# Normalising attention probabilities on ScalarE, with a new order of VectorE's work in a head pair

### What does this kernel compute?

```python
# sparse attention, per block of 128 queries (8 heads of 64, 2 key heads)
_, idx = lax.top_k(score, topk)
logits = einsum('bqcgd,bqncd->bqcgn', qg, k_sel) * (SA_HEAD_DIM ** -0.5)
p = jax.nn.softmax(logits, axis=-1)
o = einsum('bqcgn,bqncd->bqcgd', p, v_sel)
...
# RWKV token shift, on the columns of the same projection
prev = concatenate([shift_prev[:, None, :], P[:, :-1]], axis=1)
X = P + (prev - P) * rwkv_mu
```

### What was edited?

In a head pair VectorE now takes the two reciprocals first, then the token shift of tiles copied in the step before, the copy of tiles that ended late, all top-k rounds, the copy of tiles that ended early in the pair's fill, and the logits of the next pair. The multiplication of the probabilities by the reciprocal sums is an activation with a scale operand on ScalarE, after the pair's exponentials; ScalarE's `filled` (the scaled copies `d_t`) stands after these.

```diff
--- before.py
+++ after.py
@@ -151,6 +151,14 @@
     return first, first + FILL_STEP[b]
 
 
+def pair_done(run):
+
+
+    first, end = fill_range(run // 8, run % 8)[0], fill_range(run // 8, run % 8 + 1)[1]
+    tiles = list(done(first, end))
+    return tiles, sum(1 for t in tiles if (t + 1) * KT - first <= 4 and run < 30)
+
+
 def mid_range(step):
 
     first = sum(MID_FILL[:step])
@@ -427,7 +435,7 @@
         sa_v, sa_wraw, sa_pe, sa_act = sem("sa_v"), sem("sa_wraw"), sem("sa_pe"), sem("sa_act")
         ix_keys, sa_wi, kd_ready = sem("ix_keys"), sem("sa_wi"), sem("kd_ready")
         ix_pe, ix_act, ix_dve = sem("ix_pe"), sem("ix_act"), sem("ix_dve")
-        at_scores, at_logits, at_exp, at_probs = sem("at_scores"), sem("at_logits"), sem("at_exp"), sem("at_probs")
+        at_scores, at_logits, at_exp, at_sums, at_probs = sem("at_scores"), sem("at_logits"), sem("at_exp"), sem("at_sums"), sem("at_probs")
         at_turned, at_values = sem("at_turned"), sem("at_values")
         at_turned_sb, at_out = sem("at_turned_sb"), sem("at_out")
 
@@ -1516,7 +1524,17 @@
                     op(ysa[rows, h // 2, t0:t0 + n], (turned if b < 4 else turned_sample)[half][rows, 0:n],
                        ACT.Copy).then_inc(at_out, 1)
 
+                def probs(run):
+
+                    b, half = run // 8, run % 2
+                    n, keys = (P, (b + 1) * P) if b < 4 else (C, T)
+                    act.wait_ge(at_sums, l * 40 + (run + 1))
+                    op(prob[0:n, half, 0:keys], prob[0:n, half, 0:keys], ACT.Copy,
+                       scale=stat[0:n, half, 3:4]).then_inc(at_probs, 1)
+
                 exps(0, 1)
+                probs(0)
+                probs(1)
                 waiting = [0]
                 ended = [[], []]
                 for run in range(0, 32, 2):
@@ -1526,11 +1544,14 @@
                         out_head(run - 1)
                     turned_head(run)
                     turned_head(run + 1)
-                    filled(waiting)
-                    waiting = list(done(fill_range(b, h)[0], fill_range(b, h + 1)[1]))
                     if run < 30:
                         for r in (run + 2, run + 3):
                             exps(r // 8, r % 8)
+                        for r in (run + 2, run + 3):
+                            probs(r)
+                    tiles, early = pair_done(run)
+                    filled(waiting + tiles[:early])
+                    waiting = tiles[early:]
                 out_head(30)
                 for run in range(31, 40):
                     b, h = run // 8, run % 8
@@ -1540,6 +1561,8 @@
                             exps((run + 1) // 8, (run + 1) % 8)
                     if run > 32:
                         out_head(run - 1)
+                    if 31 < run < 39:
+                        probs(run + 1)
                     if run == 32:
                         filled(waiting)
                     if b == 4:
@@ -1549,6 +1572,7 @@
                     if run == 31:
                         out_head(31)
                         exps(4, 0)
+                        probs(32)
                 out_head(39)
 
 
@@ -2081,36 +2105,35 @@
                     b, half = run // 8, run % 2
                     n, keys = (P, (b + 1) * P) if b < 4 else (C, T)
                     dve.wait_ge(at_exp, l * 40 + (run + 1))
-                    v.reciprocal(stat[0:n, half, 3:4], stat[0:n, half, 2:3])
-                    settle()
-                    v.tensor_scalar(prob[0:n, half, 0:keys], prob[0:n, half, 0:keys], stat[0:n, half, 3:4], None,
-                                    ALU.mult).then_inc(at_probs, 1)
+                    v.reciprocal(stat[0:n, half, 3:4], stat[0:n, half, 2:3]).then_inc(at_sums, 1)
 
                 def rounds_beside(run):
 
                     for rounds in STEP_ROUNDS.get(run, ()):
                         topk(*rounds)
 
-                arrived = [0]
+
+
+                shifting, late = [], [0]
                 logits(0, 1)
                 for run in range(0, 32, 2):
-                    b, h = run // 8, run % 8
+                    normalised(run)
+                    normalised(run + 1)
                     if run == 2:
                         rope(l, 15, s_raw, s_tcos, s_trot, s_cos, s_sin, ysa[:, 3, :])
                         settle()
-
+                    token_shift(shifting)
+                    shift_raws(late)
                     rounds_beside(run)
-                    normalised(run)
-                    normalised(run + 1)
-                    shift_raws(arrived)
                     rounds_beside(run + 1)
-                    token_shift(arrived)
-                    arrived = list(done(fill_range(b, h)[0], fill_range(b, h + 1)[1]))
+                    tiles, early = pair_done(run)
+                    shift_raws(tiles[:early])
+                    shifting, late = late + tiles[:early], tiles[early:]
                     if run < 30:
                         for r in (run + 2, run + 3):
                             logits(r // 8, r % 8)
-                assert all(t >= N_RW for t in arrived)
-                shift_raws(arrived)
+                assert all(t >= N_RW for t in shifting + late)
+                shift_raws(late)
                 logits(4, 0)
 
                 ended = []
```

### What does the profiler show before the change?

How to read it: one execution, slowest core, us unless ns; L and a number is a source line. 1 busy time by engine, 2 the same in 40 slices (tenths; PEclk the granted TensorE clock), 3 DMA queues, 4 the chain that set the end, 5 groups by cost and what they waited for, 6 DMA issues and landing times.

```text
span 2566.7 us, 62432 instructions
## 1 busy us (share of the span) xinstructions
PE 2481.8 (97%) x24614; PEld 2351.5 (92%) x24614; DVE 1221.2 (48%) x2248; ACT 588.8 (23%) x1155; POOL 1344.2 (52%) x1780
## 2 busy tenths in 40 slices
PE   8998999999989999999999989999999899999998
PEld 7997888899979999999999978888999799999998
DVE  5357886544465322121443578856544653121224
ACT  4122233322232211011230223233221422010112
POOL 7634443512137766666775445434222477666665
PEclk9999999999999999999999999999999999999999
DMA  5212112311144222222242221223111442222221
GB/s 207 92 38 90 58 59 97 116 40 41 42 166 152 82 89 83 82 82 82 82 151 71 68 77 58 72 80 115 41 36 61 173 138 83 83 83 82 82 82 70
DMA packets 67690, 223.78 MB, mean 87 GB/s; under 512 B 8736, under 2 KB 9632, under 8 KB 66432
## 3 DMA queue, kind: packets, MB, share of 16 engines
q1 hardware_dynamic: 44496, 159.08, 18.5%
q10 hardware_dynamic: 22960, 61.34, 6.9%
HBM read 190.25 MB, written 29.03 MB: 85 GB/s over the span
## 4 chain that ended last, share of the span: by engine, by line
PE 85%; DVE 7%; DVEq 4%; issue 2%; ACT 1%; DMA 1%; ACTq 1%; POOL 0%; SPq 0%
PE dense L559 70%; PE mix L559 13%; DVEq L1675 3%; DVE region_b L1949 1%; DVE region_b L2069 1%; DVE region_b L1981 1%; PE mix L984 1%; POOL w_lo L546 0%; DVE region_b L2086 0%; DMA region_b<-region_b 0%; ACT in_hi L1137 0%; DVE x L1951 0%; DVE x L1967 0%; ACT region_b L1137 0%; DVE region_b L2055 0%
## 5 line engine op out<-in xcount | busy, mean ns | idle before, releaser
L542 POOL TENSOR_SCALAR w_hi<-w_raw 128x512 fp32r<-128x512 f32 x592 | 381.7, 663 | 1177.0 <-PE dense L559 928.9
L546 POOL TENSOR_TENSOR w_lo<-w_raw,w_hi 128x256 fp32r<-128x256 f32 x1184 | 962.5, 844 | 24.7
L559 PE MATMUL dense<-in_hi,w_hi 128*128 128x288 f32 x2432 | 680.0, 294 | 16.2 <-DVE in_lo L2181 15.3
L559 PE MATMUL dense<-act_hi,w_hi 128*128 128x288 f32 x2272 | 677.1, 309 | 17.5 <-POOL w_lo L546 12.6
L559 PE MATMUL dense<-in_lo,w_hi 128*128 128x288 f32 x2432 | 679.1, 295 | 0.0
L559 PE MATMUL dense<-act_lo,w_hi 128*128 128x288 f32 x2272 | 652.4, 298 | 0.0
L559 PE MATMUL dense<-act_hi,w_lo 128*128 128x288 f32 x2272 | 538.7, 298 | 0.0
L559 PE MATMUL dense<-in_hi,w_lo 128*128 128x288 f32 x2432 | 522.9, 297 | 0.0
L559 PEld LDWEIGHTS dense<-in_hi,w_hi 128*128 128x128 f32 x2432 | 459.1, 189 | 18.5 <-DVE in_lo L2181 16.8
L559 PEld LDWEIGHTS dense<-act_hi,w_hi 128*128 128x128 f32 x2272 | 436.1, 192 | 35.5 <-DVE act_lo L1693 11.1
L559 PEld LDWEIGHTS dense<-in_lo,w_hi 128*128 128x128 f32 x2432 | 459.4, 189 | 0.0
(11 more groups left out here) (201 smaller groups left out, 2513.8 us busy)
## 6 DMA issues: line engine op xcount, KB each, us to landing
w_raw<-in_stream SPq DMA_DIRECT2D x296, 512.0 KB, 3.3
region_b<-gate_scratch ACTq DMA_DIRECT2D x48, 288.0 KB, 2.9
gate_scratch<-region_b ACTq DMA_DIRECT2D x36, 288.0 KB, 2.2
x_scratch<-x ACTq DMA_DIRECT2D x2, 2304.0 KB, 13.2
y_scratch<-y_mix ACTq DMA_DIRECT2D x2, 2304.0 KB, 7.5
x<-x_scratch ACTq DMA_DIRECT2D x2, 2304.0 KB, 10.1
y_mix<-y_scratch ACTq DMA_DIRECT2D x2, 2304.0 KB, 9.0
gate_scratch<-region_a ACTq DMA_DIRECT2D x12, 288.0 KB, 2.4
```

The costliest lines, as they stand in the source:

```text
L542: hi = nc.gpsimd.tensor_scalar(w_hi[:, v, c], w_raw[:, s, c], 1.0, 1.0, ALU.mult, ALU.mult)
L546: lo = nc.gpsimd.tensor_tensor(w_lo[:, v, c], w_raw[:, s, c], w_hi[:, v, c].bitcast(F32), ALU.subtract)
L559: return nc.tensor.matmul(out, lhsT, rhs, start=start, stop=stop, skip_group_check=True)
```

### How fast was the old version?

| | |
|---|---|
| time, median of 3 runs | 2569.2 us (2565.81 to 2570.72) |
| profiled execution, its own time | 2568.46 us |
| its span in the trace | 2566.7 us |
| busy: PE (TensorE matmul) | 2481.8 us, 97% |
| busy: DVE (VectorE) | 1221.2 us, 48% |
| busy: ACT (ScalarE) | 588.8 us, 23% |
| busy: POOL (GpSimd) | 1344.2 us, 52% |
| chain that ended last: PE, DVE, DVEq | 85%, 7%, 4% of the span |
| chain, costliest VectorE lines | L1675 (drain) 3%, L1949 (top-k) 1%, L2069 (token shift) 1%, L1981 (logits) 1% |

### What was expected?

VectorE was taken to bound ten of sixteen head pairs, TensorE the rest. Nine pairs about 1.4 us longer make 12.6 us a layer, 25 in two, trimmed to 22 us: 2591 us, range 2566 to 2612 at 8 in 10.

### Did it help?

Run time went up by 0.99%.

The changed kernel took 2593.97 us (median, 2589.23 to 2599.68) against 2569.96 us for the kernel before in the same series: 24.0 us slower, a ratio of 1.0099 with a 95% interval of 1.0085 to 1.0113. The profiled execution took 2589.23 us; its span of 2587.1 us is 20.4 us longer than that of the trace before. TensorE's mean granted clock was 0.982 in both traces, so the clock doesn't explain the difference between them.

What follows compares the result with a forecast made beforehand.

Steps and rivals of the forecast that it cites:

- VectorE bounds most of the loop: Attention loop: VectorE's own sequence sets the pace in ten of sixteen head pairs, each about 11 us; after that TensorE's matmuls.
- a token shift 2.4 us after VectorE is free: Head of a pair: token shift waits for exponentials, ScalarE's multiplications and scaled copy, until about 320.1 against 317.64.
- nine steps in the stretch up to 347 us: Attention loop, about 239 to 347 us: nine pairs a layer with a token shift, each about 1.4 us longer.
- little behind it: Blocks beyond 347 us: bound by TensorE, so they should move little.
- 12.6 us a layer: Attention loop: nine pairs about 1.4 us longer add 12.6 us in each layer, 25 us in two.
- The other side: Both layers' loops: waits hidden, only 0.7 us saved in each of ten pairs counts, about 2555 us; faster by over 0.2%: 0.17.

Runs made afterwards that it cites:

- run 19: Not a follow-up kernel: the second head of the third block's second pair in the attention loop; its logits stand at 342.69 us before, 348.68 us after.

### Why was the prediction right?

- **The cause.** The change makes the kernel 24.0 us slower because VectorE, which sets the pace of the attention loop, now waits for ScalarE at the head of its steps: for the exponentials (9.5 us in the first layer's loop) and, behind two multiplications and the scaled copy, at the token shift (16.2 us, where it had been 2.1). The second wait is the main cause: with the token shift moved behind half of the top-k rounds, and the other engines' lists untouched, the kernel took 2571.95 us against 2568.19 us for the kernel before, though its waits for the exponentials were still 11.1 us. With only the multiplications taken out of that wait, and VectorE's list untouched, it took 2578.72 us against 2566.55 us.

- **The pace.** The step that VectorE bounds most of the loop held: the loop grew by 12.4 us in the first layer and 12.2 us in the second. The kernel's forecast was 2591 us; it took 2593.97.

- **The size of one step.** Forecast was a token shift 2.4 us after VectorE is free; at 256 keys it came after 2.14 us (309.61 to 311.75). Two multiplications took 0.89 us, not the 0.66 us of two equally wide copies out of PSUM from which they had been sized; the hand-overs were shorter than supposed.

- **Where the time was lost, and the luck in the sum.** Forecast were nine steps in the stretch up to 347 us, each about 1.4 us longer, and little behind it, where TensorE set the pace before. From the start of the loop to the logits of run 19 (342.69 us before, 348.68 us after), a stretch with eight token-shift steps, the changed kernel lost 8.1 us, about 1.0 us a step; behind that it lost a further 4.3 us, since VectorE's chain now went on to 392 us, thirteen pairs in place of ten. So the forecast of 12.6 us a layer came close to 12.4 us by two misses that cancel: too much for a step, too few steps. The waits give much the same sum: 13.5 us of first waits at the token shift and 9.5 us at the exponentials, less an estimated 0.7 us saved in each of thirteen pairs (9.1 us), is 13.9 us.

- **The other side.** The way to about 2555 us was said to be open if the waits were hidden and only the saved multiplications counted. A kernel on that side exists: with rounds and scaled copies back in the old order, and the multiplication on ScalarE, it took 2548.58 us against 2566.55 us. Hiding the waits on VectorE's side alone wasn't enough: with only VectorE's list in the old order it took 2579.97 us against 2568.19 us, and TensorE waited 17.2 us in the first layer for ScalarE's output copies, last in its list.

- **Both parts of the change.** With the multiplication back on VectorE and the new order kept, the kernel took 2580.27 us against 2568.19 us. So the new order, with its early copy of tiles, costs about 12 us by itself, and the multiplication on ScalarE a further 12 us or so in that order. In the old order of both engines the kernel with it gained 18.0 us, of which a part can be the early copy's or the clock's.

- **What pages say.** The Trainium skill (ScalarE: Activation LUTs, Rules for kernel authors) budgets about 0.3 us and 0.83 ns an element for one activation whose bias is an operand per partition, as the exponential's is here; an estimate from it is 0.51 us at 256 elements. The trace agrees: the 256-wide exponential took 0.51 us.

What stays open: the early copy of tiles was in every one of these kernels but the one before, and wasn't tried by itself, so neither its part in the new order's 12 us nor in the 18.0 us of gain is known.

### What carries over to other kernels?

Before moving an operation from a busy engine to an idle one, write down what each engine does in order after the hand-over: an engine that sets the pace must have independent work between asking and needing the answer, as the top-k rounds were here. The idle engine's list matters as much, since what stands behind the moved operation waits with it: with VectorE's list in the old order, moving ScalarE's scaled copies out from between the multiplications and the output copies changed a loss of 11.8 us into a gain of 18.0 us. The Trainium skill (ScalarE: Activation LUTs, Rules for kernel authors) advises multiplications on VectorE and not on ScalarE, by their speed per element (its figure is for bf16). Here, in fp32, the trace agrees on the speed: the two multiplications took 0.89 us on ScalarE and 2 x 0.35 us on VectorE. Even so, with both engines' lists in the old order the kernel with them on ScalarE was 18.0 us faster than the one before, though how much of that is theirs isn't shown.

### What did the hardware show beside this?

A 128x256 activation with a scale operand from SBUF to SBUF took longer than a copy of the same width out of PSUM: two took 0.89 us here, against 0.66 us for two copies. And freeing 37.0 us of VectorE's time didn't shorten the kernel, while ScalarE, 24% busy, came to hold VectorE up for 25.7 us (16.2 + 9.5) in the first layer's loop: the busy shares gave no hint of either.
